# Seven partial products in place of eight for two weight chunks of a fused two-block network

### Which function is being tuned?

```python
def hybrid_mixer(h, w_in, ...):
    proj = h @ w_in                      # 512 x 1024 times 1024 x (512 + 3*512 + 512 + 8)
    u_s5, qkv, z, a_gate, b_gate = jnp.split(proj, splits, axis=-1)
    y_s5 = s5_mixer(u_s5, ...)
    y_gdn = gdn_mixer(qkv, z, a_gate, b_gate, ...)
    return jnp.concatenate([y_s5, y_gdn], axis=-1) @ w_out

def gdn_mixer(qkv, z, a_gate, b_gate, conv_w, ...):
    qkv = jax.nn.silu(causal_depthwise_conv(qkv, conv_w))
    q, k, v = jnp.split(qkv, 3, axis=-1)
    q = l2norm(heads(q)) * (GDN_HEAD_DIM ** -0.5)
    k = l2norm(heads(k))
    ...
    o = gated_delta_rule(q, k, v, g, beta)
    return rmsnorm(o, gdn_norm_g) * jax.nn.silu(zh)
```

### What does the change do?

The products of chunk 3 (values) and chunk 4 (output gate) are each cut into blocks: inputs in two halves, channels in two halves, tokens in two halves. Eight block products would give the four result blocks; the change makes seven, of sums and differences of blocks, and adds their results up. One partial product is 2 x 4 matmuls of 256 tokens. The token-side sums `t1` to `t4` are made once for both chunks and the weight-side sums `s1` to `s4` once for each, all on GpSimd. The sums stand in the ring slots of chunks 1 and 2, so the load of `LATE[0]` and of all behind it waits for the end of chunk 4's products and for the convolutions. VectorE adds the partial results into SBUF (seven additions for each chunk), ScalarE moves three out of PSUM, and the values are then convolved from SBUF rather than from PSUM. The scores of tiles 2 and 3 stand after the fifth of chunk 4's seven partial products, and the keys and values are turned one of the 20 steps earlier.

Core of the diff:

```diff
+        half_t = [slice(0, HALF // 2), slice(HALF // 2, HALF)]
+        quarter = lambda ap: ap.rearrange("p (k n) -> p k n", k=4)
+        first_slot, second_slot = (m.ring[:, (IN0 + n) % RING, :] for n in (1, 2))
+        b_of = quarters(m.a_t)
+        t1, t2, t4, s1 = (quarter(first_slot[:, n * D:(n + 1) * D]) for n in range(4))
+        s2, s4 = (quarter(second_slot[:, n * D:(n + 1) * D]) for n in range(2))
+        t3 = b_of[0, 1]
+        v_rows = second_slot[:, 2 * D:4 * D].rearrange("p (n t) -> p n t", n=4)
+        rows_at = {3: (v_rows[:, 0:2, :], v_rows[:, 2:4, :]), 4: (m.z_t[:, 0:2, :], m.z_t[:, 2:4, :])}
+        both_p = lambda bank: ps[:, bank, :].rearrange("p (b t) -> p b t", b=2)
+        def block_of(q, a, b):
+            w = m.ring[:, (IN0 + q) % RING, :].rearrange("p (k n) -> p k n", k=KD)
+            return w[:, 4 * b:4 * b + 4, 2 * a * P:2 * (a + 1) * P]
+        def multiplied(eng, q, what):
...
@@ -358,7 +394,10 @@
                 sp.wait_ge(m.x_in, 16)
                 for k in range(2):
                     sp.dma_start(d["y_rows"][k * T:(k + 1) * T].rearrange("(t p) n -> p t n", p=P), m.x[:]).then_inc(finite, 16)
-                m.stream.load(sp, IN0 + RING, LATE[7])
+                m.stream.load(sp, IN0 + RING, LATE[0])
+                m.stream.wait_used(sp, IN0 + 4)
+                sp.wait_ge(conv, 12)
+                m.stream.load(sp, LATE[0], LATE[7])
...
+                def weights_added(q):
+                    return {"s1": (s1, block_of(q, 1, 0), block_of(q, 1, 1), ALU.add),
+                            "s2": (s2, s1, block_of(q, 0, 0), ALU.subtract),
+                            "s4": (s4, block_of(q, 0, 1), s2, ALU.subtract),
+                            "s3": (block_of(q, 1, 0), block_of(q, 0, 0), block_of(q, 1, 0), ALU.subtract)}
...
+                m.stream.wait(pool, IN0 + 3)
+                pool.tensor_tensor(t1, b_of[0, 1], b_of[0, 0], ALU.subtract).then_inc(perm_own, 1)
+                pool.tensor_tensor(*v_sums["s1"]).then_inc(perm_own, 1)
+                summed(pool, 3, "t1")
+                pool.tensor_tensor(t2, b_of[1, 1], t1, ALU.subtract).then_inc(perm_own, 1)
+                m.stream.wait_used(pool, IN0 + 2)
+                summed(pool, 3, "s1")
+                pool.tensor_tensor(*v_sums["s2"]).then_inc(perm_own, 1)
+                summed(pool, 3, "s2")
+                pool.tensor_tensor(*v_sums["s4"]).then_inc(perm_own, 1)
+                summed(pool, 3, "t2")
+                pool.tensor_tensor(t4, b_of[1, 0], t2, ALU.subtract).then_inc(perm_own, 1)
+                pool.tensor_tensor(*v_sums["s3"]).then_inc(perm_own, 1)
+                pool.tensor_tensor(t3, b_of[1, 1], b_of[0, 1], ALU.subtract).then_inc(perm_own, 1)
+                m.stream.wait(pool, IN0 + 4)
+                multiplied(pool, 3, "p5")
+                pool.tensor_tensor(*z_sums["s1"]).then_inc(perm_own, 1)
+                multiplied(pool, 3, "p6")
+                summed(pool, 4, "s1")
+                pool.tensor_tensor(*z_sums["s2"]).then_inc(perm_own, 1)
+                multiplied(pool, 3, "p3")
+                summed(pool, 4, "s2")
+                pool.tensor_tensor(*z_sums["s4"]).then_inc(perm_own, 1)
+                pool.tensor_tensor(*z_sums["s3"]).then_inc(perm_own, 1)
+                summed(pool, 4, "s3")
...
-                    o, z = tap_sum(n), ps[:, n % 4, :]
+                    o, z = tap_sum(n), ps[:, n % 4, :] if n < 8 else v_rows[:, n - 8, :]
...
+                def c11(q):
+                    (to, moved), _ = ([r[:, :, h] for h in half_t] for r in rows_at[q])
+                    moved_out(dve, q, "p1")
+                    multiplied(dve, q, "p2")
+                    tt(to, moved, both_p(1), ALU.add).then_inc(x_out, 1)
+                def u2(q):
+                    (_, moved), (to, _) = ([r[:, :, h] for h in half_t] for r in rows_at[q])
...
+                    tt(to, moved, both_p(3), ALU.add).then_inc(x_out, 1)
+                def u4(q):
+                    (_, to), (sums, p5) = ([r[:, :, h] for h in half_t] for r in rows_at[q])
+                    if q == 3:
+                        multiplied(dve, q, "p5")
+                        p5 = both_p(2)
+                    else:
+                        moved_out(dve, q, "p5")
+                    added_up(dve, q, "u2")
+                    tt(to, sums, p5, ALU.add).then_inc(x_out, 1)
+                def c12(q):
+                    (_, to), _ = ([r[:, :, h] for h in half_t] for r in rows_at[q])
+                    multiplied(dve, q, "p3")
+                    added_up(dve, q, "u4")
+                    tt(to, to, both_p(0), ALU.add).then_inc(x_out, 1)
...
+                def u3(q):
+                    _, (to, _) = ([r[:, :, h] for h in half_t] for r in rows_at[q])
+                    multiplied(dve, q, "p7")
+                    tt(to, to, both_p(1), ALU.add).then_inc(x_out, 1)
+                def c22(q):
+                    _, (sums, to) = ([r[:, :, h] for h in half_t] for r in rows_at[q])
+                    added_up(dve, q, "u3")
+                    tt(to, sums, both_p(2) if q == 3 else to, ALU.add).then_inc(x_out, 1)
+                def c21(q):
+                    _, (to, _) = ([r[:, :, h] for h in half_t] for r in rows_at[q])
+                    multiplied(dve, q, "p4")
+                    added_up(dve, q, "c22")
+                    tt(to, to, both_p(3 if q == 3 else 0), ALU.add).then_inc(x_out, 1)
...
-                for n in range(5, 11):
-                    convolve(n)
+                convolve(5)
+                convolve(6)
+                convolve(7)
                 dve.wait_ge(gd, 3)
                 tt(BG, BETA, EGC, ALU.mult).then_inc(lvc, 1)
+                c11(3)
+                u2(3)
+                u4(3)
+                c12(3)
+                convolve(8)
+                u3(3)
+                c22(3)
+                convolve(9)
                 dve.wait_ge(ssum, 8)
                 st.link(ts(length, ps[:, 4, :], EPS, None, ALU.add))
                 dve.reciprocal(length, length).then_inc(rec, 1)
+                c21(3)
+                convolve(10)
+                for n in range(4):
+                    normalise(n)
+                c11(4)
                 convolve(11)
-                for n in range(8):
+                for n in range(4, 8):
                     normalise(n)
+                u2(4)
+                u4(4)
                 dve.wait_ge(lvc, 4)
-                for t in range(0, NT, 2):
-                    bounded(t)
-                    if t == 0:
-                        bounded(1)
-                    lower(t)
-                    if t:
-                        bounded(t + 1)
-                    lower(t + 1)
+                bounded(0)
+                bounded(1)
+                lower(0)
+                lower(1)
+                c12(4)
+                bounded(2)
+                lower(2)
+                bounded(3)
+                lower(3)
                 dve.wait_ge(x1, 4)
                 for i in range(3):
                     mask(i)
+                u3(4)
+                c22(4)
+                c21(4)
...
                 def last_tap(n):
-                    product_of(act, 4 + n)
+                    if n < 8:
+                        product_of(act, 4 + n)
+                    else:
+                        added_up(act, 3, "c12" if n < 10 else "c21")
                     if 2 <= n < 10:
                         act.wait_ge(sil, n - 1)
-                    act.activation(tap_sum(n), ps[:, n % 4, :], ACT.Copy, scale=at(m.par, "conv_w")[:, 4 * n + 3:4 * n + 4])\
+                    act.activation(tap_sum(n), ps[:, n % 4, :] if n < 8 else v_rows[:, n - 8, :], ACT.Copy, scale=at(m.par, "conv_w")[:, 4 * n + 3:4 * n + 4])\
                        .then_inc(term, 1)
...
-                def z_out(n):
-
-                    product_of(act, 16 + n)
-                    act.activation(m.z_t[:, n, :], ps[:, n % 2, :], ACT.Copy).then_inc(copied, 1)
+                def block_out(q, what):
+                    bank, home, h = (0, 0, 1) if what == "p1" else (2, 1, 1)
+                    multiplied(act, q, what)
+                    act.activation(rows_at[q][home][:, :, half_t[h]], both_p(bank), ACT.Copy).then_inc(rows, 1)
...
+                block_out(3, "p1")
                 gelu(3)
                 silu(6)
-                last_tap(8)
                 silu(7)
-                last_tap(9)
                 back_out(3)
                 act.wait_ge(sil, 8)
                 act.wait_ge(x_out, 8)
                 for n in range(4):
                     length_of(n)
-                last_tap(10)
+                last_tap(8)
+                last_tap(9)
                 for n in range(4, 8):
                     length_of(n)
+                act.wait_ge(rec, 1)
+                act.activation(length, length, ACT.Sqrt).then_inc(root, 1)
+                last_tap(10)
+                block_out(4, "p1")
+                last_tap(11)
```

(121 more changed lines are left out.)

### Where does the old version spend its time?

How to read it: one execution, slowest core, us unless ns; L and a number is a source line. 1 busy time by engine, 2 the same in 40 slices (tenths; PEclk the granted TensorE clock), 3 DMA queues, 4 the chain that set the end, 5 groups by cost and what they waited for, 6 DMA issues and landing times. The chain is left out here.

```text
span 1358.8 us, 20624 instructions
## 1 busy us (share of the span) xinstructions
PE 1294.1 (95%) x8322; PEld 734.3 (54%) x8322; DVE 637.9 (47%) x1307; ACT 337.9 (25%) x579; POOL 243.6 (18%) x364
## 2 busy tenths in 40 slices
PE   6999999999999987989999999999999999999997
PEld 3555535865446332333378888888864643333332
DVE  7739646445656321222479996143544622111007
ACT  6422342434111100101344664101001111111113
POOL 4100000002000211111137546905300001010000
PEclk9999999999999998989999999999999999999999
DMA  9811110146556999999942211312135588999994
GB/s 372 368 63 63 63 62 2 65 170 236 212 237 216 394 422 424 422 425 425 409 160 89 97 62 63 122 65 78 61 145 227 210 306 342 422 393 423 385 415 189
DMA packets 43825, 315.98 MB, mean 233 GB/s; under 512 B 7256, under 2 KB 7264, under 8 KB 25040
## 3 DMA queue, kind: packets, MB, share of 16 engines
q1 hardware_dynamic: 35688, 296.34, 54.7%
q0 software_dynamic: 7584, 17.23, 3.4%
q10 hardware_dynamic: 456, 1.08, 0.2%
HBM read 302.11 MB, written 22.56 MB: 239 GB/s over the span
## 5 line engine op out<-in xcount | busy, mean ns | idle before, releaser
L2243 PE MATMUL m_ps<-store,par 128*32 128x512 f32 (+2 forms) x896 | 148.6, 594 | 0.0
L1135 PE MATMUL mix_ps<-y_t,store 128*128 128x512 f32 x320 | 142.7, 599 | 0.0
L2243 PE MATMUL mix_ps<-store,par 128*32 128x512 f32 (+2 forms) x608 | 120.3, 622 | 18.5 <-issue 8.1
L2131 POOL DMA_INDIRECT y_t<-x_rows,m_token x25 | 25.5, 1019 | 460.1 <-DVE m_token L2117 204.1
L1135 PEld LDWEIGHTS mix_ps<-y_t,store 128*128 128x128 f32 x320 | 59.2, 190 | 71.6 <-issue 70.7
L2957 PE MATMUL mix_ps<-y_t,store 128*128 128x256 f32 x432 | 96.2, 379 | 0.0
L2243 PEld LDWEIGHTS m_ps<-store,par 128*32 128x32 f32 (+2 forms) x896 | 46.0, 119 | 81.2 <-issue 81.2
L2957 PEld LDWEIGHTS mix_ps<-y_t,store 128*128 128x128 f32 x432 | 82.1, 190 | 13.7 <-issue 2.6
L2385 DVE TENSOR_TENSOR m2r_a<-m2r_a,m_ps 128x256 f32<-128x256 f32 x22 | 9.3, 421 | 170.7 <-ACT m2r_a L2306 170.7
L2243 PEld LDWEIGHTS mix_ps<-store,par 128*32 128x32 f32 (+2 forms) x608 | 38.0, 127 | 79.8 <-issue 79.7
L2265 PE MATMUL m_ps<-store,m2r_a 128*32 128x512 f32 (+2 forms) x448 | 76.3, 595 | 1.1 <-issue 0.6
(11 more groups left out here) (811 smaller groups left out, 2329.1 us busy)
## 6 DMA issues: line engine op xcount, KB each, us to landing
store<-in_gu SPq DMA_DIRECT2D x51, 2048.0 KB, 15.8
store<-in_dn SPq DMA_DIRECT2D x51, 1024.0 KB, 19.5
store<-in_w_in SPq DMA_DIRECT2D x14, 2048.0 KB, 10.6
store<-in_w_ada SPq DMA_DIRECT2D x12, 2048.0 KB, 9.6
mods<-in_gu SPq DMA_DIRECT2D x8, 2048.0 KB
store<-in_w_out SPq DMA_DIRECT2D x4, 2048.0 KB, 8.6
mods<-in_dn SPq DMA_DIRECT2D x8, 1024.0 KB
store<-y_rows SPq DMA_DIRECT2D x8, 1024.0 KB, 10.6
```

What stands on the lines that cost most here:

```text
L1135: last = pe.matmul(ps[:, bank_of(n), :], w[:, k, j * P:(j + 1) * P], m.a_t[:, k, :], start=(k == 0), stop=(k == KD - 1))
L2131: pool.indirect_dma_start(to, None, c.x_rows, bass.IndirectOffsetOnAxis(c.token[:, i:i + 1], 0), bounds_check=T - 1, oob_is_err=False).the ...
L2243: last = pe.matmul(ps[who, 2 + j % 2, :], xt[:, k, who], w[:, k, :], start=(k == 0), stop=(k == KD - 1))
```

### How long did it take before?

| | |
|---|---|
| time, median of 3 runs | 1359.98 us (1357.0 to 1364.36) |
| the profiled execution, its own time | 1360.58 us |
| its span | 1358.8 us |
| mean granted TensorE clock | 0.989 |
| TensorE busy (share of the span) | 1294.1 us (95%) |
| VectorE busy | 637.9 us (47%) |
| ScalarE busy | 337.9 us (25%) |
| GpSimd busy | 243.6 us (18%) |

### What was predicted before the run?

The prediction took TensorE to bound the kernel where the change acts: 7.1 us saved minus about 2.5 us of new waits gives 4.5 us, so 1355.5 us, with a range of 1350.5 to 1363.

### Did it help?

About level: a run takes 0.27% less time than it did.

The changed kernel takes 1356.02 us (median of 17 runs, 1352.34 to 1357.95), the kernel before 1359.98 us (17 runs beside them, 1356.14 to 1364.36). The ratio is 0.9973 with a 95% interval of 0.9964 to 0.9982: 2.4 to 4.9 us faster. The profiled execution of the changed kernel took 1355.88 us.

What follows compares the result with a forecast made beforehand.

Steps and rivals of the forecast that it cites:

- within 0.5%: Whole kernel: the outcome that its time changes by no more than 0.5% either way, given a chance of 0.63.
- TensorE bounds the stage, so what it saves moves everything behind it: From 160 to 240 us: TensorE busy 39.30 and 39.47 of each 40 us, so its savings move everything behind.
- The twelve sums on GpSimd: Changed stage: twelve weight sums of 1024 elements at about 2.7 us each, 32 us, on an otherwise idle GpSimd.
- The saving is 7.1 us, by 57.1 us for eight products less 49.9 us for fourteen partial ones: TensorE, changed stage: full products at 7.13 us each replaced by partial ones at 3.56 us each, 7.1 us less.
- 2 to 3 us of new TensorE waits at the first score and the scores next to it: Scores after the second spreading: VectorE must first add, convolve and normalise four rows, costing TensorE 2 to 3 us.
- The chain on VectorE: Before the scores: fourteen additions, 9.6 us, stand in the chain of lengths, reciprocal, normalising and scores that TensorE follows.

### Why was the prediction right in its time and wrong in one of its steps?

The time forecast was 1355.5 us and 1356.02 us were measured; the range of 1350.5 to 1363 us holds it, and "within 0.5%", to which most of the chance was given, is what came. That the number came so close is in part luck, as the third and fourth of these steps show.

- *TensorE bounds the stage, so what it saves moves everything behind it*: right. TensorE was busy 39.30 of 40 us from 160 to 200 us both before and after, and in the changed kernel with an eighth partial product made for each chunk the stage took 77.98 us instead of 71.07 us. The twelve sums on GpSimd, eight of weights and four of tokens, took 29.2 us where 32 us were forecast (2.35 to 2.81 us each), and held TensorE up nowhere.
- *The saving is 7.1 us, by 57.1 us for eight products less 49.9 us for fourteen partial ones*: nearly. The stage became 6.58 us shorter. From start to start the fourteen partial products took 49.7 us, as forecast; the eight full ones took 56.3 us, since their busy time of 7.13 us each counts an end that overlaps with what follows.
- *2 to 3 us of new TensorE waits at the first score and the scores next to it*: this step failed. TensorE's only wait from 150 us to the end of the stage is one of 0.7 us for ScalarE's squares, before and after the change (the two lines below); the first score followed its partial product without a wait. The chain on VectorE was not late at that place. The sum came out, by luck, because of two other losses that the forecast didn't name. The first of the 20 steps behind the stage waits 1.44 us for the last addition of the output gate, 0.91 us more idle than before. And the steps themselves took 42.78 us instead of 39.15 us.
- *The load order*: it was described with the change but had no term in the sum, and it is the largest loss. Because the weight sums and the values lie in two ring slots until the end, four loads of 2 MB that had come one by one now come in one burst during the steps.

TensorE's waits from 150 us to the end of the stage (line, what it waited for: total, times, longest), before and then after:

```profile
PE mix_ps L1212 <- ACT store L883: 0.7, 1, 0.7
```

```profile
PE mix_ps L1418 <- ACT store L1031: 0.7, 1, 0.7
```

The main cause of the measured outcome: TensorE does fourteen partial products instead of eight full ones in a stage that it bounds, which is worth 6.58 us, and in the 20 steps behind it the burst of late loads costs most of the 4.54 us that are lost again. The number that shows the second half: with one load issued before the steps and three behind them, the changed kernel took 1351.44 us instead of 1356.16 us and its steps 37.25 us instead of 43.90 us; so arranged, it is 0.52% (0.37 to 0.67%) faster than the kernel before, 7.1 us. With the load order alone put into the kernel before, its steps rose from 39.15 to 42.20 us; with all four loads held until the steps were done they took 37.23 us. That last kernel was slower as a whole, 1361.69 us, since the first late product then waited 8.8 us for its weights.

Two things stay open. First, the single traces add up to less than the timed gain: leaving the first 40 us out, which the change doesn't touch, they show 2.6 us of gain (6.58 - 0.91 - 3.63 + 0.6), at the lower edge of the measured 2.4 to 4.9 us. The steps beside the burst vary by more than that from trace to trace (39.8 to 43.9 us in the four traces of kernels with partial products and the burst), so one trace does not give their mean.

Second, what stops TensorE in the burst was not isolated. Six of the eight traces, that of the kernel before among them, have ten such gaps in the steps, and each of the ten ends 2.3 to 2.6 us after a transfer of 16 KB on the queue that carries instructions (looked for in windows of 0.05 us): in the changed kernel such transfers lie at 238.80 and 245.15 us, and TensorE resumed at 241.33 and 247.65 us. Such transfers run without the loads too (with all four held, at 235.80, 241.75 and 245.20 us) and TensorE has no gap there, so the transfer alone does not stop it. It may be that it comes too late: behind a transfer at 231.6 us the next lies at 235.25 us with one load and at 238.80 us beside the burst, where TensorE had not yet had a gap in the steps in either. The page of the profile counts this queue over the whole span:

```profile
q8 instruction: 68, 1.11, 0.3%
```

68 packets and 1.11 MB are 16.3 KB each. The Trainium skill ("Runtime: NRT & Kernel Launch", section "Instruction fetch mechanics") says that an engine's instruction memory is refilled in blocks of 16 KiB over a DMA queue of its own, and that crossing a block is mostly hidden. The size agrees with this trace. That it is hidden agrees with the trace with the loads held, where the steps have no such gap, and not with the traces in the burst, if this refill is the cause; that it is, is argued from the times alone.

The fall of the clock after a gap is no small part of the loss, in two of three traces the larger one. In the first trace of the changed kernel the gaps are 3.65 us of the 5.55 us by which its steps exceed those with the loads held, and 1.90 us are left; in its repeat the gap is 2.30 us of 6.67 us, and 4.37 us are left. In windows of 1 us the clock was at half speed for some 3.4 us in the first and 10.2 us in the repeat; half of these times, 1.7 and 5.1 us, is an estimate of what that cost. In the kernel before with the burst the gap grew by 0.11 us and the steps by 3.05 us, with the clock at half speed for some 6.8 us. In the two other kernels with partial products and the burst, whose clock stayed full, 0.5 us is left. In the repeat of the changed kernel the clock was 0.51 and 0.50 of full speed from 245 to 255 us, that is 1.2 of 2.4 GHz, after TensorE had been idle for 2.30 us; in the changed kernel with the turning of tokens put back, whose gaps were 0.97, 1.13 and 0.43 us, it stayed at 1.00. The length of a gap alone does not tell: the clock fell after one of 1.79 us in the kernel before with the burst, and stayed at 1.00 after one of 1.88 us with the eighth partial product. The Trainium skill ("TensorE: Matmul & The Clock Gate", section "Part 1: The HAM clock gate (the "warmup" mystery)") names these two rates as the only states of this gate; the means of 0.79 and 0.86 in the first trace are then mixtures of both in a window.

### What carries over to other kernels?

An algebraic saving on the bounding engine arrives almost whole if its helpers have idle engines to run on and its results are waited for late; check the last consumer (here the first step behind the stage) rather than the ones in the middle. When a change borrows buffers as scratch, the loads that used to fill them come later and together: price the place to which they move, and spread them, with at least one early enough for its first reader. A gap that no engine ended, beside a full DMA, is a reason to move the transfers before looking for a dependence; and where the profile names an engine, compare the time at which that engine was done with the time at which the gap ended.

### What did the runs show of the hardware that was not expected?

A burst of loads slowed work that reads none of the loaded data: at 400 to 415 GB/s TensorE had gaps of up to 2.4 us without a releaser, none in the same steps with the loads held. A good part of the loss came after the gaps, at the fallen clock.

GpSimd's sums slowed two instructions of VectorE. The convolution of the values now reads two operands from SBUF, and its usual time is 0.75 us; timeline of VectorE, then of GpSimd, in the changed kernel:

```profile
180.62 1.47 DVE L564 SCALAR_TENSOR_TENSOR store<-store,par 128x511 f32<-128x511 f32 x1 [0.79 <-ACT store L1008]
182.13 2.73 DVE L565 SCALAR_TENSOR_TENSOR store<-store,par 128x510 f32<-128x510 f32 x1
184.89 0.75 DVE L566 SCALAR_TENSOR_TENSOR store<-store,par 128x509 f32<-128x509 f32 x1
```

```profile
179.19 2.36 POOL L506 TENSOR_TENSOR store<-store 128x1024 f32<-128x1024 f32 x1 [2.29 <-PE mix_ps L1290]
181.51 2.80 POOL L507 TENSOR_TENSOR store<-store 128x1024 f32<-128x1024 f32 x1
```

The first of them took 1.47 us and ended 0.54 us after one of GpSimd's sums, the second took 2.73 us and ended 0.55 us after GpSimd's last sum; the next took 0.75 us again. The Trainium skill ("SBUF — State Buffer", section "SBUF: two separate sides") has VectorE instructions with two SBUF inputs and GpSimd exclude each other for a whole instruction, with the later one blocked; this trace agrees. It cost nothing at the end, since TensorE had work in that time.
